# Half of the PEER layer's first products placed in its selection and gate stages, in a two-layer hybrid trunk on one core

## The chip, the cores and the metric

The kernel runs on one core of a Trainium2 chip. The metric is the time of one execution on the device in microseconds (us), as the median of the runs shown. The engines are TensorE (PE in the profile; PEld is its weight load), VectorE (DVE), ScalarE (ACT), GpSimd (POOL) and SyncE (SP), whose queue (SPq) issues the large transfers.

## What is computed

The reference is a trunk of two layers over 384 rows of 1024 elements (128 context rows, 256 latent rows). Each layer has a mixer (retention and mLSTM in layer 0, two kinds of attention in layer 1) and then a PEER channel mixer with 16384 experts, 128 first keys by 128 second keys. The mixer is the same before and after the change, so the PEER layer is what matters:

```python
q = (x @ w_q).reshape(N, PEER_HEADS, 2, PK_DIM // 2)
s = jnp.einsum("nhcd,ckd->nhck", q, sub_keys).astype(jnp.float32)
s1, i1 = lax.top_k(s[:, :, 0], PK_TOPK)
s2, i2 = lax.top_k(s[:, :, 1], PK_TOPK)
cand_s = (s1[..., :, None] + s2[..., None, :]).reshape(N, PEER_HEADS, PK_TOPK * PK_TOPK)
top_s, pos = lax.top_k(cand_s, PK_TOPK)
gate = jax.nn.softmax(top_s, axis=-1).astype(h.dtype)
act = jax.nn.gelu(jnp.einsum("thkd,td->thk", u_tab[ib], xb)) * gb
out = jnp.einsum("thk,thkd->td", act, v_tab[ib])
```

Eight heads each pick 16 of the 16384 experts for every row. A modulation (shift, scale, gate from a condition through `ada_w`) stands around each sub-layer, and a layer norm behind it.

## The kernel before

Nothing is gathered. The kernel computes all 16384 experts for all 384 rows and multiplies by a dense matrix of gates that is zero where an expert was not picked. A **key block** is the 128 experts of one first key; there are 128 of them per layer. In each layer `peer` (L1188) runs four stages, each a block of engine programs with a barrier of all engines at its end:

- `transpose_modulate` (L210) turns X, modulates it to HT and splits it into a high and a low part in the reduced fp32 format (HH, HL). SP loads the query weights ahead.
- `peer_select` (L669). TensorE makes the query products (L729, fp32) and the scores (L709); ScalarE copies them out of PSUM. VectorE finds the 16 best of each (`top16`), forms the candidates, finds the 16 best of these, and turns their places into key numbers with passes over 2048 elements in 16 bits (L825 to L829). Three transposes per 128 rows (`picks`) bring first key, second key and gate to GI. No expert is worked on in this time.
- `peer_gates` (L837). For every row t, the dense 128x128 gate matrix is a sum of outer products: a one-hot of the first keys (stationary) times a gated one-hot of the second keys, one fp32 product per row (L932). VectorE and ScalarE make the one-hots four rows at a time; ScalarE copies the result to `spread` (L981), and SP stores it in DRAM (`spread_gates`). In layer 0 the modulation of layer 1 is computed here too (L939, L922).
- `peer_experts` (L1004), a loop over the key blocks. Per block, the **hidden product** (L1088) takes 24 products of 128x384: eight slices of D times three parts (high*high, high*low, low*high). ScalarE applies gelu (L1130), VectorE multiplies by the gates (L1166) and splits the result (L1169, L1171), and the **out product** (L1104) adds 18 products of 128x512 into six banks of PSUM. U and V come in chunks of four blocks (JC = 4) by SP; for each block ScalarE makes the high parts (L1118, L1124) and VectorE the low parts (`u_lo` L1151, `v_lo` L1156). TensorE runs hidden(j+1) ahead of out(j).

The order of work on each engine is the order in which its program is written; engines meet only through semaphores:

```python
def step(it, jj, first, last):
    if not (last and jj == BODY - 1):
        if not first or jj >= 1:
            pe.wait_ge(g_done, it * BODY + jj)
        hidden(it, jj + 1)
    b = jj % 2
    pe.wait_ge(a_done, it * BODY + (jj + 1))
    pe.wait_ge(vl, it * BODY + (jj + 1))
```

## Time and profile before

| | us |
|---|---|
| median of 3 runs (lowest, highest) | 3643.89 (3641.54, 3648.51) |
| span of the profiled execution | 3646.5 |
| TensorE busy in it | 3253.8 (89%) |
| VectorE busy | 1872.8 (51%) |
| ScalarE busy | 1183.3 (32%) |
| layer 0: select, gates, experts start at | 466.6, 639.1, 874.4 |
| layer 1: select, gates, experts start at | 2227.6, 2398.9, 2554.2 |

The profiled execution is known by its span, from its first to its last instruction; the runs' own times stand in the first row, and the span lies between their median and the highest. Busy time is the time in which an engine has an instruction in it; it is an average over stages with different limits, so the table of starts is what to read it with. The clock granted to TensorE is given per stretch as a share of 2.4 GHz: 1.00 is the upper level, 0.50 is 1.2 GHz.

### The profile page before, as it was taken

To read this page: it belongs to the slowest core of one execution; us is meant where nothing else is said; L and a number is where in the kernel's file an instruction comes from. 1 tells how busy PE (TensorE), PEld (TensorE's weight loads), DVE (VectorE), ACT (ScalarE), POOL (GpSimd) and SP (SyncE) were. 2 spreads that over 40 slices of the span, in tenths; PEclk is the share of its full clock that TensorE was granted. 3 is DMA by queue.
4 is the path that set the end of the run, shared out by engine and by line. 5 is a ranking of instruction groups with operands and counts; after the bars stand their busy time and mean duration, and the time that the engine had idled before them with its cause. 6 is when DMAs were issued, how large, how long until landed. Compare 5 with 4: busy or idle time off the path is not lost. (4 is left out here: it accounts for less than half of the span.)

```text
span 3646.5 us, 46239 instructions
## 1 busy us (share of the span) xinstructions
PE 3253.8 (89%) x17304; PEld 2795.8 (77%) x17304; DVE 1872.8 (51%) x3994; ACT 1183.3 (32%) x1817; POOL 15.6 (0%) x24
## 2 busy tenths in 40 slices
PE   8995693998999999999996888556999999999997
PEld 2795392456999999999995857545999999999996
DVE  0324669664444444444445445998444444444445
ACT  0332010675322222223332331069323333333331
POOL 0000000000000000000000000000000000000000
PEclk9996896999999999999997899789999999999998
DMA  7321020765444444443431202034544444444450
GB/s 288 128 75 70 18 95 0 277 217 223 141 153 144 164 137 152 148 164 135 150 110 70 99 12 94 1 139 184 196 141 164 150 146 141 164 146 150 141 174 19
DMA packets 135421, 485.05 MB, mean 133 GB/s; under 512 B 5856, under 2 KB 105376, under 8 KB 108448
## 3 DMA queue, kind: packets, MB, share of 16 engines
q1 hardware_dynamic: 133920, 480.55, 36.9%
q10 hardware_dynamic: 1152, 3.20, 0.2%
q8 instruction: 58, 0.95, 0.1%
q0 software_dynamic: 256, 0.07, 0.0%
q14 instruction: 35, 0.29, 0.0%
HBM read 430.18 MB, written 53.61 MB: 133 GB/s over the span
## 5 line engine op out<-in xcount | busy, mean ns | idle before, releaser
L1088 PE MATMUL hidden_ps<-h_hi,u_hi 128*128 128x384 f32 x2048 | 688.7, 336 | 17.9 <-DVE u_lo L1151 17.9
L1088 PE MATMUL hidden_ps<-h_hi,u_lo 128*128 128x384 f32 x2048 | 688.9, 336 | 0.0
L1088 PE MATMUL hidden_ps<-h_lo,u_hi 128*128 128x384 f32 x2048 | 687.4, 336 | 0.0
L1104 PE MATMUL out_ps<-v_hi,act_lo 128*128 128x512 f32 x1536 | 602.7, 392 | 0.0
L1104 PE MATMUL out_ps<-v_lo,act_hi 128*128 128x512 f32 x1536 | 602.1, 392 | 0.0
L1104 PE MATMUL out_ps<-v_hi,act_hi 128*128 128x512 f32 x1536 | 597.2, 389 | 0.0
L1156 DVE TENSOR_TENSOR v_lo<-v_slot,v_hi 128x1024 fp32r<-128x1024 f32 x256 | 313.8, 1226 | 500.9 <-ACT v_hi L1124 500.9
L1124 ACT ACTIVATE v_hi<-v_slot 128x1024 fp32r<-128x1024 f32 x256 | 271.1, 1059 | 675.9 <-PE out_ps L1104 675.9
L1166 DVE TENSOR_TENSOR act<-gelu,w_ring 128x384 f32<-128x384 f32 x256 | 143.0, 558 | 620.1 <-ACT gelu L1130 620.1
L1088 PEld LDWEIGHTS hidden_ps<-h_hi,u_hi 128*128 128x128 f32 x2048 | 385.9, 188 | 27.9 <-ACT u_hi L1118 18.1
L1088 PEld LDWEIGHTS hidden_ps<-h_lo,u_hi 128*128 128x128 f32 x2048 | 385.7, 188 | 9.8
L1130 ACT ACTIVATE gelu<-hidden_ps 128x384 f32<-128x384 f32 x256 | 126.0, 492 | 802.4 <-PE hidden_ps L1088 802.4
L1088 PEld LDWEIGHTS hidden_ps<-h_hi,u_lo 128*128 128x128 f32 x2048 | 385.4, 188 | 0.0
L1104 PEld LDWEIGHTS out_ps<-v_hi,act_lo 128*128 128x128 f32 x1536 | 288.1, 188 | 60.7
L1104 PEld LDWEIGHTS out_ps<-v_lo,act_hi 128*128 128x128 f32 x1536 | 288.1, 188 | 55.4
L1104 PEld LDWEIGHTS out_ps<-v_hi,act_hi 128*128 128x128 f32 x1536 | 288.5, 188 | 54.4
L1151 DVE TENSOR_TENSOR u_lo<-u_slot,u_hi 128x1024 fp32r<-128x1024 f32 x256 | 311.7, 1218 | 19.0 <-ACT u_hi L1118 19.0
L932 PEld LDWEIGHTS spread_ps<-second_gated,first_one_hot 128*128 128x128 f32 x1536 | 192.6, 197 | 133.4 <-issue 74.7
L1118 ACT ACTIVATE u_hi<-u_slot 128x1024 fp32r<-128x1024 f32 x256 | 269.2, 1052 | 13.1 <-PEq L841 13.1
L932 PE MATMUL spread_ps<-second_gated,first_one_hot 128*128 128x128 f32 x1536 | 226.8, 293 | 39.8 <-DVE second_gated L902 32.1
L981 ACT ACTIVATE spread<-spread_ps 128x512 f32<-128x512 f32 x192 | 216.8, 1129 | 69.7 <-PE spread_ps L932 69.6
L729 PE MATMUL q_ps<-HT,peer_wq 128*128 128x128 f32 x1536 | 183.3, 282 | 5.9 <-PEq L214 5.9
(300 smaller groups left out, 3374.9 us busy)
## 6 DMA issues: line engine op xcount, KB each, us to landing
u_slot<-in_peer_u SPq DMA_DIRECT2D x64, 2048.0 KB, 8.2
v_slot<-in_peer_v SPq DMA_DIRECT2D x64, 2048.0 KB, 8.4
ada_w_ring<-in_ada_w SPq DMA_DIRECT2D x24, 2048.0 KB, 8.8
spread_gates<-spread SPq DMA_DIRECT2D x24, 2048.0 KB, 6.3
w_ring<-spread_gates SPq DMA_DIRECT2D x64, 768.0 KB, 7.0
even_w_ring<-in_even_w SPq DMA_DIRECT2D x16, 1024.0 KB, 4.9
peer_wq<-in_peer_w_q SPq DMA_DIRECT2D x8, 2048.0 KB, 17.5
odd_w_ring<-in_odd_w SPq DMA_DIRECT2D x6, 1536.0 KB, 6.5
```

The source lines that it names most:

```text
L729: mm = pe.matmul(PJ[:, g % 2, i * P:(i + 1) * P], W[:, c, k, i * P:(i + 1) * P], HT[:, k, t * P:(t + 1) * P], start=(k == 0), stop=(k == K ...
L932: mm = pe.matmul(PW[:, q % 4, k * P:(k + 1) * P], LT[:, q % RB, k, :], RT[:, q % RB, k, :], start=True, stop=True)
L981: act.activation(WS[:, g, :, 4 * k:4 * k + 4].rearrange("p j t -> p t j"), PW[:, q % 4, :].rearrange("p (t j) -> p t j", t=4), ACT.Copy).t ...
L1088: mm = pe.matmul(PH_[:, b, 0:T], u[:, b, k * P:(k + 1) * P], x[:, k, :], start=(k == 0 and n == 0), stop=(k == KB - 1 and n == 2))
L1104: mm = pe.matmul(PO[:, t, c, :], a[:, b, t * P:(t + 1) * P], x[:, b, c * CH:(c + 1) * CH], start=(first and jj == 0 and n == 0), stop=(las ...
L1118: act.activation(UH[:, jj % 2, :], U[s][:, jj % JC, :], ACT.Copy).then_inc(uh, 1)
L1124: act.activation(VH[:, jj % 2, :], V[s][:, jj % JC, :], ACT.Copy).then_inc(vh, 1)
L1130: act.activation(G[:, jj % 2, :], PH_[:, jj % 2, 0:T], ACT.Gelu_apprx_tanh).then_inc(g_done, 1)
L1151: dve.tensor_tensor(UL[:, jj % 2, :], U[jj // JC % 2][:, jj % JC, :], UH[:, jj % 2, :].bitcast(F32), ALU.subtract).then_inc(ul, 1)
L1156: dve.tensor_tensor(VL[:, jj % 2, :], V[jj // JC % 2][:, jj % JC, :], VH[:, jj % 2, :].bitcast(F32), ALU.subtract).then_inc(vl, 1)
L1166: dve.tensor_tensor(A[:, b, :].rearrange("p (g t) -> p g t", t=TG), G[:, b, :].rearrange("p (g t) -> p g t", t=TG), W[:, jj // JC, :, (jj ...
```

## The change

The peer layer is rebuilt around 64 of the 128 hidden products (`EARLY = 64`).

- `peer_select` and `peer_gates` become one block, `peer_front`. TensorE's program in it is a fixed list: 16 turns (one per head and key half) of query product, scores of the turn before, one hidden product; then 9, 3 and 3 hidden products, each followed by the `picks` of 128 rows; then 4 hidden products; then 24 turns of `gates(h)` (16 rows) and one hidden product; then 5 hidden products. ScalarE and VectorE have lists to match, with the high and low part of U for block n+2 or n+1 in each turn.
- The gelu outputs of the 64 early blocks are stored in DRAM in fours (`hidden_early`) and come back in the expert stage.
- The query product changes its form: from fp32 products of 128x128 to three parts of 128x384 with split weights (16 x 24 products). Selection goes by head and key half over all 384 rows, not by 128 rows.
- The gate products change from one fp32 product per row to three in 16 bits (the gate is split in three), 48 per `gates(h)`. Their operands come from VectorE alone, in five passes over 2048 elements (`one_hots`): the ScalarE part is gone. Keys and gates are stored twice side by side, so that each operand has pairs of neighbours; the same is done in `key_numbers`.
- Layer 1's modulation, made in layer 0, moves from the gate stage to the 16 turns: 48 pieces of four fp32 products of 128x256, whose outputs lie on partitions 0, 32, 64 and 96.
- `peer_experts` runs 32 chunks of four in the order 16, 0, 17, 1 and so on (`ORDER`): four whole blocks (hidden and out), then four blocks of which only the out product is left. All loops are written out, and tiles have fixed places in one arena.

The diff, cut to what sets order and cost (P = 128, T = 384, PH = 8, TT = 3):

```diff
+        EARLY = 64
+        SEL_N = 2 * PH
+        TAIL_N, GATE_N, LAST_N = (9, 3, 3, 4), T // 16, 5
+        assert SEL_N + sum(TAIL_N) + GATE_N + LAST_N == EARLY
...
+        def hidden_products(pe, PH_, UH, UL, HH, HL, n, uh, ul, g_done, h_done):
...
+            if n >= 2:
+                pe.wait_ge(g_done, n - 1)
+            b = n % 2
...
+        def peer_front(l, M, shared, ada):
...
+                    def query(b):
...
+                        for k in range(KB):
+                            for part, (w, x) in enumerate(((WQH, HH), (WQH, HL), (WQL, HH))):
+                                mm = pe.matmul(PQ[:, b % 2, 0:T], w[:, b % 2, k, :], x[:, k, :],
+                                               start=(k == 0 and part == 0), stop=(k == KB - 1 and part == 2))
...
+                    def mod_piece(m):
...
+                        for i in range(4):
+                            mm = pe.matmul(PR[32 * i:32 * i + 2, half % 2, 0:256], CT[:, 4 * kg + i, :], AW[:, m % SLOTS, i, :],
+                                           start=(kg == 0), stop=(kg == 1))
...
+                    def gates(h):
+                        pe.wait_ge(lr_ready, h + 1)
+                        for q in range(4 * h, 4 * h + 4):
+                            if q >= 4:
+                                pe.wait_ge(w_taken, q - 3)
+                            for k in range(4):
+                                tok = 4 * (q % 4) + k
+                                for part in range(3):
+                                    mm = pe.matmul(PW[:, q % 4, k * P:(k + 1) * P], L[:, h % 2, tok, :], R[:, h % 2, part, tok, :],
+                                                   start=(part == 0), stop=(part == 2))
+                            mm.then_inc(w_done, 1)
...
+                    for b in range(SEL_N):
+                        query(b)
...
+                        if b:
+                            scores(b - 1)
...
+                        hidden(b)
...
+                    for t, few in enumerate(TAIL_N):
+                        for _ in range(few):
+                            hidden(n)
...
+                        if t < TT:
...
+                            picks(t)
+                    for h in range(GATE_N):
+                        gates(h)
+                        hidden(n)
+                        n += 1
+                    for _ in range(LAST_N):
+                        hidden(n)
+                        n += 1
...
+                    def one_hots(h):
+                        if h >= 2:
+                            dve.wait_ge(w_done, 4 * (h - 2) + 4)
...
+                        v.mark(dve.tensor_tensor(pairs(RM[:, :, :]), each(I2), keys, ALU.is_equal))
+                        dve.tensor_tensor(pairs(L[:, h % 2]), each(I1), keys, ALU.is_equal)
+                        v.wait()
+                        for part, g in enumerate((G1, G2, G3)):
+                            ins = dve.tensor_tensor(pairs(R[:, h % 2, part]), pairs(RM[:, :, :]), each(g), ALU.mult)
+                        ins.then_inc(lr_ready, 1)
+                        dve.wait_ge(lr_ready, h + 1)
+
...
+                    for b in range(SEL_N):
+                        low_part(b + 1)
+                        if b + 2 < SEL_N:
+                            query_low(b + 2)
+                        if b:
+                            select_keys(b - 1)
+                            if b % 2 == 0:
+                                select_pairs(b // 2 - 1)
+                    n = SEL_N + 1
+                    low_part(n)
+                    select_keys(SEL_N - 1)
+                    low_part(n + 1)
+                    select_pairs(PH - 1)
+                    low_part(n + 2)
...
+                    for t in range(TT):
...
+                            key_numbers(t, c)
+                            low_part(n)
+                            n += 1
+                            key_sums(t, c)
+                            if c == 0:
+                                low_part(n)
+                                n += 1
+                    low_part(n)
+                    for t in range(TT):
+                        split_gate(t)
+                    low_part(n + 1)
+                    n += 2
+                    one_hots(0)
+                    for h in range(GATE_N):
+                        if n < EARLY + 2:
+                            low_part(n)
+                            n += 1
+                        if h + 1 < GATE_N:
+                            one_hots(h + 1)
+                    while n < EARLY + 2:
+                        low_part(n)
+                        n += 1
...
+        def peer_experts(l, M, shared, out=None):
...
+                ORDER = [c for pair in zip(range(EARLY // JC, CHUNKS), range(EARLY // JC)) for c in pair]
+                AT = {c: m for m, c in enumerate(ORDER)}
+                BLOCKS = [JC * c + j for c in ORDER for j in range(JC)]
+                PLACE = {n: o for o, n in enumerate(BLOCKS)}
 
...
+                    for o in range(N_KEYS):
+                        if o + 1 < N_KEYS and BLOCKS[o + 1] >= EARLY:
+                            hidden(BLOCKS[o + 1])
+                        outs(o)
 
```

Where it moves instructions. First VectorE in the gate stage before: per four rows one pass for the first one-hots (L899) and three for the gated ones (L902), no `u_lo`.

```order
L899 TENSOR_TENSOR first_one_hot<-CST,picks 128x512 [waits w_done_1]
L902 TENSOR_SCALAR second_gated<-CST,picks 128x128 x3
L899 TENSOR_TENSOR first_one_hot<-CST,picks 128x512 [waits w_done_1]
L902 TENSOR_SCALAR second_gated<-CST,picks 128x128 x3
L899 TENSOR_TENSOR first_one_hot<-CST,picks 128x512 [waits w_done_1]
```

VectorE now, in the middle of the gate turns. `u_lo` (L1023) is the low part of U for one block; the first row here is number 34, the second 35, the third 36, counted from 0. The five rows between are `one_hots(h)`; from h = 2 they wait for `w_done`, the end of `gates(h-2)`.

```order
L1023 TENSOR_TENSOR u_lo_2899<-u_slot_1_2896,u_hi_2898 128x1024 [waits uh_ready_1,one_hots_ready_1]
L1127 TENSOR_TENSOR second_one_hot_3040<-second_at_3044,iota_b_3050 128x2048 [waits w_done_1]
L1128 TENSOR_TENSOR first_one_hot_3039<-first_at_3043,iota_b_3050 128x2048
L1131 TENSOR_TENSOR second_gated_3041<-second_one_hot_3040,gate_hi_3045 128x2048 [waits v_step_5]
L1131 TENSOR_TENSOR second_gated_3041<-second_one_hot_3040,gate_mid_3046 128x2048
L1131 TENSOR_TENSOR second_gated_3041<-second_one_hot_3040,gate_lo_3047 128x2048
L1023 TENSOR_TENSOR u_lo_2899<-u_slot_1_2896,u_hi_2898 128x1024 [waits uh_ready_1,one_hots_ready_1]
L1127 TENSOR_TENSOR second_one_hot_3040<-second_at_3044,iota_b_3050 128x2048 [waits w_done_1]
L1128 TENSOR_TENSOR first_one_hot_3039<-first_at_3043,iota_b_3050 128x2048
L1131 TENSOR_TENSOR second_gated_3041<-second_one_hot_3040,gate_hi_3045 128x2048 [waits v_step_5]
L1131 TENSOR_TENSOR second_gated_3041<-second_one_hot_3040,gate_mid_3046 128x2048
L1131 TENSOR_TENSOR second_gated_3041<-second_one_hot_3040,gate_lo_3047 128x2048
L1023 TENSOR_TENSOR u_lo_2899<-u_slot_1_2897,u_hi_2898 128x1024 [waits uh_ready_1,one_hots_ready_1]
```

The low parts have moved in between the one-hots; low part 35 stands behind `one_hots(2)`, which waits for `gates(0)`, and so on to `one_hots(23)`.

TensorE in the gate stage before (layer 0): four rows, then one product of the modulation.

```order
L932 MATMUL spread_ps<-second_gated,first_one_hot 128x128 [waits w_taken_1,act_one_hots_1,lr_ready_1]
L932 MATMUL spread_ps<-second_gated,first_one_hot 128x128 x3
L939 MATMUL mod_row_ps<-ada_w_ring,cond_t 2x512
L932 MATMUL spread_ps<-second_gated,first_one_hot 128x128 [waits w_taken_1,act_one_hots_1,lr_ready_1]
L932 MATMUL spread_ps<-second_gated,first_one_hot 128x128 x3
L939 MATMUL mod_row_ps<-ada_w_ring,cond_t 2x512
```

TensorE now: the end of hidden product 35, `gates(1)` in four quads of 12, and the first products of hidden product 36, which wait for `u_lo` 36.

```order
L695 MATMUL hidden_ps<-h_hi_2894,u_lo_2899 128x384
L880 MATMUL spread_ps<-second_gated_3041,first_one_hot_3039 128x128 [waits w_taken_1,one_hots_ready_1]
L880 MATMUL spread_ps<-second_gated_3041,first_one_hot_3039 128x128 x11
L880 MATMUL spread_ps<-second_gated_3041,first_one_hot_3039 128x128 [waits w_taken_1]
L880 MATMUL spread_ps<-second_gated_3041,first_one_hot_3039 128x128 x11
L880 MATMUL spread_ps<-second_gated_3041,first_one_hot_3039 128x128 [waits w_taken_1]
L880 MATMUL spread_ps<-second_gated_3041,first_one_hot_3039 128x128 x11
L880 MATMUL spread_ps<-second_gated_3041,first_one_hot_3039 128x128 [waits w_taken_1]
L880 MATMUL spread_ps<-second_gated_3041,first_one_hot_3039 128x128 x11
L695 MATMUL hidden_ps<-h_hi_2894,u_hi_2898 128x384 [waits g_done_1,ul_ready_1,uh_ready_1]
L695 MATMUL hidden_ps<-h_lo_2895,u_hi_2898 128x384
```

A hidden product stands behind each `gates(h)`: number 35 + h behind `gates(h)`.

VectorE in the expert stage now, where the fourth whole block passes into out-only blocks (`hidden_ring` in place of `gelu`):

```order
L1323 TENSOR_TENSOR u_lo_2899<-u_slot_1_2897,u_hi_2898 128x1024 [waits uh_ready_1]
L1328 TENSOR_TENSOR v_lo_8756<-v_slot_1_8753,v_hi_8755 128x1024 [waits vh_ready_1]
L1345 TENSOR_TENSOR act_8758<-hidden_ring_2900,w_ring_1_8754 128x384 [waits o_done_2,w_in1_1,hidden_in0_1]
L1348 CAST act_hi_8759<-act_8758 128x384 [waits a_made_1]
L1349 TENSOR_TENSOR act_lo_8760<-act_8758,act_hi_8759 128x384 [waits v_step_6]
L1328 TENSOR_TENSOR v_lo_8756<-v_slot_1_8753,v_hi_8755 128x1024 [waits vh_ready_1]
L1345 TENSOR_TENSOR act_8758<-hidden_ring_2900,w_ring_1_8754 128x384 [waits o_done_2]
L1348 CAST act_hi_8759<-act_8758 128x384 [waits a_made_1]
L1349 TENSOR_TENSOR act_lo_8760<-act_8758,act_hi_8759 128x384 [waits v_step_6]
```

In an out-only block `u_lo` is gone, and the gates are multiplied with what came back from DRAM.

## Rows read from the trace of the kernel before

**Rows 1.** The page, part 1: busy us (share), instructions, of TensorE.

```profile
PE 3253.8 (89%) x17304; PEld 2795.8 (77%) x17304; DVE 1872.8 (51%) x3994; ACT 1183.3 (32%) x1817; POOL 15.6 (0%) x24
```

**Rows 2.** Stretches of both peer layers: length, busy us per engine, granted clock, DMA.

```profile
466.60:639.10 172.50, 105.53 (x873) 104.27 (x873) 138.70 (x652) 18.33 (x35) 0.00 (x0) 0.80 0.07 29
639.10:874.40 235.30, 217.66 (x1056) 117.12 (x1056) 140.37 (x385) 161.36 (x300) 0.00 (x0) 0.94 0.63 232
874.40:1940.00 1065.60, 1065.38 (x5376) 969.92 (x5376) 489.93 (x640) 319.81 (x384) 0.00 (x0) 1.00 0.43 147
2227.60:2398.90 171.30, 103.07 (x873) 101.81 (x873) 138.65 (x652) 18.25 (x35) 0.00 (x0) 0.80 0.07 28
2398.90:2554.20 155.30, 110.81 (x769) 95.39 (x769) 138.42 (x383) 146.40 (x288) 0.00 (x0) 0.96 0.45 190
2554.20:3619.40 1065.20, 1065.20 (x5376) 969.79 (x5376) 489.82 (x639) 319.73 (x384) 0.00 (x0) 1.00 0.42 147
```

**Rows 3.** The timeline, 888 to 898 us: start, length, engine, operation.

```profile
888.98 0.33 PE L1088 MATMUL hidden_ps<-h_hi,u_hi 128*128 128x384 f32 x1
...
893.16 0.39 PE L1104 MATMUL out_ps<-v_hi,act_hi 128*128 128x512 f32 x1
...
897.28 0.33 PE L1088 MATMUL hidden_ps<-h_hi,u_hi 128*128 128x384 f32 x1
```

**Rows 4.** Groups by line: count | busy us, mean ns | idle before.

```profile
L1151 DVE TENSOR_TENSOR u_lo<-u_slot,u_hi 128x1024 fp32r<-128x1024 f32 x256 | 311.7, 1218 | 19.0 <-ACT u_hi L1118 19.0
...
L1166 DVE TENSOR_TENSOR act<-gelu,w_ring 128x384 f32<-128x384 f32 x256 | 143.0, 558 | 620.1 <-ACT gelu L1130 620.1
...
L981 ACT ACTIVATE spread<-spread_ps 128x512 f32<-128x512 f32 x192 | 216.8, 1129 | 69.7 <-PE spread_ps L932 69.6
...
L1124 ACT ACTIVATE v_hi<-v_slot 128x1024 fp32r<-128x1024 f32 x256 | 271.1, 1059 | 675.9 <-PE out_ps L1104 675.9
```

**Rows 5.** The timeline of VectorE: selection of the keys of four rows.

```profile
485.59 0.87 DVE L775 MAX8 key_top<-scores 128x8 f32<-128x128 f32 x4 [18.84 <-ACT scores L746]
...
490.48 0.28 DVE L786 FIND_INDEX8 key_at<-key_top,scores_rest 128x8 uint32<-128x128 f32 x1
```

**Rows 6.** Groups by line: three passes over 2048 elements in 16 bits.

```profile
L825 DVE TENSOR_TENSOR is_digit<-digit_b,iota_b 128x2048 bf16<-128x2048 bf16 x12 | 27.5, 2292 | 0.4
...
L829 DVE TENSOR_REDUCE picked<-is_digit 128x128 f32<-128x2048 bf16 x12 | 27.4, 2286 | 0.4
...
L828 DVE TENSOR_TENSOR is_digit<-is_digit,key_at_b 128x2048 bf16<-128x2048 bf16 x12 | 14.7, 1224 | 0.4
```

**Rows 7.** The timeline of TensorE: query products, spread gates, modulation rows.

```profile
655.74 1.02 PE L939 MATMUL mod_row_ps<-ada_w_ring,cond_t 128*2 128x512 f32 x2
...
2311.58 7.31 PE L729 MATMUL q_ps<-HT,peer_wq 128*128 128x128 f32 x64
...
2335.93 9.09 PE L729 MATMUL q_ps<-HT,peer_wq 128*128 128x128 f32 x64
...
2455.64 1.13 PE L932 MATMUL spread_ps<-second_gated,first_one_hot 128*128 128x128 f32 x8 [0.38 <-DVE second_gated L902]
```

**Rows 8.** Stretches around an idle time of TensorE in layer 1's selection.

```profile
2319.00:2323.00 4.00, 0.00 (x0) 0.00 (x0) 3.79 (x22) 0.00 (x0) 0.00 (x0) 0.95 0.00 0
2323.00:2324.00 1.00, 0.00 (x0) 0.00 (x0) 0.97 (x4) 0.00 (x0) 0.00 (x0) 0.50 0.00 0
...
2335.00:2339.00 4.00, 4.00 (x21) 4.00 (x20) 3.90 (x4) 0.60 (x1) 0.00 (x0) 0.50 0.00 0
...
2340.00:2341.00 1.00, 1.00 (x11) 1.00 (x11) 1.00 (x1) 0.00 (x0) 0.00 (x0) 1.00 0.00 0
```

**Rows 9.** The timeline of TensorE at the start of layer 1's expert stage.

```profile
2554.66 0.52 PE L1088 MATMUL hidden_ps<-h_lo,u_hi 128*128 128x384 f32 x1
...
2557.86 0.46 PE L1088 MATMUL hidden_ps<-h_hi,u_lo 128*128 128x384 f32 x1
```

**Rows 10.** DMA issues: count, KB each, median us to landing.

```profile
u_slot<-in_peer_u SPq DMA_DIRECT2D x64, 2048.0 KB, 8.2
```

More of the change, by code:

```diff
@@ new lines, in mod_turn, with hidden @@
+                    def mod_turn(half):
+                        pe.wait_ge(row_ready, half + 1)
+                        for c in range(2):
+                            at = (half * 2 + c) * 2
+                            mm = pe.matmul(PM[:, at:at + 2], ROW[:, half % 2, c * P:(c + 1) * P], PICK[:, 0:2], start=True, stop=True)
+                        mm.then_inc(mod_turned, 1)
+                    def hidden(n):
+                        hidden_products(pe, PH_, UH, UL, HH, HL, n, uh, ul, g_done, h_done)
@@ L736, in _ @@
-                    scores(TT * NG - 1)
-                    for t in range(TT):
-                        picks(t)
+                    def gates(h):
[9 more added lines that the diff above has]
+                            mm.then_inc(w_done, 1)
@@ new lines, in _ @@
+                    scores(SEL_N - 1)
+                    if ada is not None:
+                        for half in range(halves_by(SEL_N - 2), HALVES):
+                            mod_turn(half)
+                    n = SEL_N
+                    for t, few in enumerate(TAIL_N):
[3 more added lines that the diff above has]
+                        if t < TT:
+                            if t == 0:
+                                pe.wait_ge(s_taken, SEL_N)
+                            if t == 0 and ada is not None:
+                                pe.wait_ge(mod_made, 1)
+                            picks(t)
@@ L1092, in step, with hidden @@
[L1092 to L1100 removed]
+                    def hidden(n):
+                        hidden_products(pe, PH_, UH, UL, HH, HL, n, uh, ul, g_done, h_done)
@@ L1182, in _ @@
+                    v_part(0)
+                    for o in range(N_KEYS):
+                        weigh(o)
+                        if BLOCKS[o] >= EARLY and BLOCKS[o] + 2 < N_KEYS:
+                            low_part(BLOCKS[o] + 2)
+                        if o + 1 < N_KEYS:
+                            v_part(o + 1)
                     dve.wait_ge(row_in, 32)
@@ L1204, in peer @@
[L1204 to L1210 removed]
+                base, size = nc.sbuf_base, nc.sbuf_bytes_remaining // 32 * 32 - 64
@@ new lines, in peer @@
+                arena = sb(st, "peer_memory", [P, size // 4])
+                M = Map(-(-base // 32) * 32, size)
+                HH = M.at("h_hi", 0, [P, KB, T], F32R)
+                HL = M.at("h_lo", 12288, [P, KB, T], F32R)
+                U = tuple(M.at(f"u_slot{n}", 24576 + 16384 * n, [P, JC, KB * P]) for n in range(2))
+                UH = M.at("u_hi", 57344, [P, 2, KB * P], F32R)
+                UL = M.at("u_lo", 65536, [P, 2, KB * P], F32R)
+                HG = M.at("hidden_ring", 73728, [P, 2, 4, T])
```

835 lines of the change are left out of this document (433 added, 402 removed).

## The prediction

> **What bounds the kernel now.** I read the page first: TensorE is busy for 89% of the span [rows 1]. That is an average, so next come the stretches [rows 2]. In the two expert stages (1065.6 and 1065.2 us) TensorE is never idle; VectorE works 490 us of it. In the two selections (172.5 and 171.3 us) TensorE works 106 and 103 us and VectorE 139; in the gate stages (235.3 and 155.3 us) TensorE has gaps too. The change wants to fill these gaps with expert work. The question is therefore not how much work moves, but which engine sets the pace of the merged stage, and how often TensorE waits for it. My sum is made on the profiled execution, whose span (3646.5) lies 2.6 us above the median of the runs.
>
> **What leaves the expert stage.** A hidden product starts at 888.98, the out product behind it at 893.16, the next hidden product at 897.28 [rows 3]: 4.18 and 4.12 us. 64 hidden products per layer leave: 64 x 4.18 = 267.5 us off. The 64 out-only blocks remain TensorE's: the loop from the end of one out product over v_hi (1.06) [rows 4], v_lo (1.22) and the three short passes (0.56, 0.36, 0.56 by size) to the out product two blocks later takes 4.0 us beside 4.12, so it costs 0. The cover is thin: 0.1 us more would cost 6 us per layer. U lands in 8.2 us [rows 10], and there are some 20 us between its issue and its use.
>
> **What the new front costs**, layer 1, from the start of the query products:
> - Start: high and low part of the first weights (1.06 + 1.22) before TensorE can begin, and the lower clock at first, 2.5 us lost: 5. What the clock costs is measured three times: 64 query records take 7.31 us at the upper clock and 9.09 behind an idle time [rows 7], and the scores before them lose another 1.0; hidden products step by 3.20/10 = 0.32 us at 1.2 GHz [rows 9], where 4.18/24 = 0.174 is normal, which cost the first one 1.9. So 1.9 to 3.0; I take 2.5.
> - 16 turns. TensorE: query 4.18 (24 products of 128x384, as hidden), scores 0.8, hidden 4.18: 9.16. VectorE: two low parts 2.44; keys of three 128-row tiles 4.0 (four took 485.59 to 490.76 [rows 5]); every second turn the pairs, 4.5: 8.7 on average. TensorE leads, VectorE keeps up within two turns: 147 us.
> - The tail to `gates(0)`. Now VectorE leads, since low part n must precede hidden product n. It does keys 4.0, pairs 4.5, digits and softmax about 8, twice `key_numbers` and sums (1.22 + 1.22 + 2.29 [rows 6]), and eight low parts: the first picks at about 41 us. Each further tile is 2 x 4.74 + 3 x 1.23 = 13.2, to 67. Then the gate splits, three low parts and two one-hot groups, one behind the other, and hidden product 34: 95.5 us for 19 hidden products, whose own work is 79.
> - The 24 gate turns. **This decides.** By the two lists, hidden product 35+h stands behind `gates(h)` on TensorE, and its low part stands on VectorE behind `one_hots(h+2)`, which waits for `gates(h)` to end. Nothing in that ring overlaps: gates(h), then one_hots(h+2), then u_lo 35+h, then hidden 35+h, then gates(h+1). The one-hots are 5 passes of 1.22 = 6.1 us, the low part 1.22 [rows 4], hand-overs 0.4: TensorE idles 7.7. Then hidden 4.2 and gates G. For G the trace has no 16-bit product. The bounds are fp32 records of the same shape, 7.31/64 = 0.112 us apart [rows 7], each of which streams twice: half, 0.056, to whole, 0.112, so 48 of them take 2.7 to 5.4. I take 0.08, 3.8 us, somewhat nearer the half, since the streaming halves and the weight load may not.
> - And the clock. In layer 1's selection TensorE stops at 2318.9; the granted clock is 1.00 until 2322.8 and 0.50 from 2323 [rows 8]. It works at 0.50 from 2335 to 2339 and is back at 1.00 from 2340. In a gate turn it idles for 7.7 us, longer than those 3.9 us from stop to fall, so I let each turn begin at 1.2 GHz and lose 2.5 us. Turn: 7.7 + 4.2 + 3.8 + 2.5 = 18.2. 22 turns hang in the ring (24 one-hot groups, two of them early), two do not: 22 x 18.2 + 16 = 416 us. ScalarE has 4 x 1.13 + 1.55 = 6.1 us per turn [rows 4] and hides.
> - Last five hidden products 21; then the last store and the barrier, 5.
>
> Front of layer 1: 5 + 147 + 95.5 + 416 + 21 + 5 = 689.5, where 171.3 + 155.3 = 326.6 stood [rows 2]. Net: 689.5 - 326.6 - 267.5 = **+95**.
>
> Layer 0 has the modulation besides. Two records of 512 columns take 0.95 us [rows 7], so a product of 256 columns some 0.43. Three pieces of four per turn are 5.2 us if they run one after the other, 1.3 if the four outputs on different partitions let them run together. The trace shows neither, and I take 3.2 with the small turning products (0.8) and drains within 4.0: a turn of 13.2, 16 of them 211 us. The tail is 1.5 longer. Front: 5 + 211 + 97 + 416 + 21 + 5 = 755, where 407.8 stood. Net: 755 - 407.8 - 267.5 = **+80**.
>
> The Trainium skill (TensorE: Matmul & The Clock Gate, Part 3, packing small matmuls) says that outputs placed at partitions 32j land in separate column groups and run concurrently. By that rule a turn would be 11.5 us, and the total 27 us lower; the trace of before has no such product.
>
> Sum: 3646.5 + 95 + 80 = 3821.5, less 2.6 to compare with the median: **3819 us**, slower by 175 (4.8%). A difference under 0.2%, 7 us, is about what a measurement of this kernel can't tell from none.
>
> **The rivals.**
> - *A, the clock holds.* If bursts of 8 us in 16 keep the upper clock, 44 turns lose no 2.5 us: 3819 - 110 = 3709. For it: for most of the first 4 us without work the clock was still up [rows 8]. Against: the idle time of a turn is nearly 8.
> - *B, the one-hot passes run at single rate.* The two rates stand in rows 6: 2.29 us for L825, which has an operand repeated in the innermost step, and 1.22 for L828, whose operands step by one. The new code lays pairs side by side to have the quick one, with an innermost run of only two elements. If that is not enough, each pass takes 1.07 more: 44 x 5 x 1.07 = 235, and 12 x 1.07 = 13 in `key_numbers`: 4067. The Trainium skill (VectorE: DVE Perf Modes, what auto-detection actually checks) asks for every tensor in 16 bits and a step of one; by that rule the pairs pass and the sum is the forecast's, as L825 and L828 agree with it.
> - *C, the cover holds, and the kernel gets faster.* If low part 35+h were ready when `gates(h)` ends, TensorE would run gates and hidden products without a gap, 8.0 us per turn with VectorE at 7.4 beside it: 44 x (18.2 - 8.0) = 449 less, 3370. It decides from 175/44 = 4.0 us saved per turn on. For it: u_hi and the U slot are ready long before. Against: the engine works its list in order, and `one_hots` of each turn stands before the low part in that list.
> - Between them lie the sizes: G at 0.056 or 0.112 (48 turns: -53 or +77), the clock at 1.9 or 3.0 (-26 or +22), the pieces (-27 or +30). No mixture of the low ones alone reaches 3644.
>
> **How the numbers follow.** Forecast 0.72, A 0.10, B 0.12, C 0.06. The predicted time is the forecast's. Its own bounds are 3819 - 106 = 3713 and 3819 + 129 = 3948; the range 3700 to 3950 takes in A and leaves out B and C. Slower: forecast, A, B and a rest, 0.93. Faster: C, 0.06. Same: 0.01.
>
> **What would show it.** Expert stages of 797 us each with TensorE at 100%; 9.2 us per turn in layer 1's selection; in the gate turns a period near 18 us, `hidden_ps` waiting for `u_lo`, `u_lo` following `second_gated`, `first_one_hot` waiting for `spread_ps`, passes of 1.22 us, and a granted clock that swings between 0.5 and 1 within each turn. A period near 8 would refute the ring, a clock of 1.00 there would be A, passes of 2.29 would be B, and waits for `v_lo` or `act_lo` in the out-only blocks would show that the 4.0 beside 4.12 was cut too fine.

## The result and the profile after

The change takes 3750.36 us (median of 4 runs, 3749.45 to 3755.18) where the kernel before takes 3644.7 in the same comparison (4 runs, of which the table ahead has 3): ratio 1.0296, 95% interval 1.028 to 1.0311, slower by 106 us. The forecast was 3819, slower by 175; the measured time lies in its range of 3700 to 3950, towards the lower end. The profiled execution has a span of 3748.2.

The page, part 1 (busy us and share of the span): TensorE's share went from 89% to 85% [rows 1], with a span 102 us longer.

```profile
PE 3188.6 (85%) x17496; PEld 2791.1 (74%) x17496; DVE 1906.2 (51%) x3491; ACT 1014.2 (27%) x1503; POOL 15.6 (0%) x24
```

The stretches of both peer layers, to be held against [rows 2]. Columns as there: length, then busy us (and instructions) of TensorE, its weight load, VectorE, ScalarE and GpSimd, granted clock, DMA share, GB/s. In order: selection turns, tail to `gates(0)`, gate turns, last five hidden products, the gap between the stages, the expert stage.

```profile
465.70:666.40 200.70, 194.41 (x1344) 163.34 (x1344) 129.46 (x581) 63.19 (x107) 0.00 (x0) 0.98 0.68 228
666.40:761.30 94.90, 83.81 (x467) 81.39 (x466) 81.12 (x130) 31.46 (x48) 0.00 (x0) 0.98 0.32 125
761.30:1149.10 387.80, 230.17 (x1729) 223.29 (x1729) 157.40 (x135) 81.20 (x144) 0.00 (x0) 0.71 0.28 113
1149.10:1170.10 21.00, 20.97 (x121) 20.65 (x120) 6.13 (x5) 7.21 (x10) 0.00 (x0) 1.00 0.76 269
1170.10:1178.80 8.70, 0.00 (x0) 0.00 (x0) 1.22 (x1) 1.43 (x2) 0.00 (x0) 0.80 0.64 226
1178.80:1976.90 798.10, 797.88 (x3840) 698.97 (x3840) 410.47 (x574) 227.05 (x255) 0.00 (x0) 1.00 0.46 167
...
2261.30:2409.80 148.50, 145.97 (x864) 146.00 (x865) 126.00 (x572) 54.21 (x81) 0.00 (x0) 0.98 0.38 135
2409.80:2505.10 95.30, 83.72 (x468) 81.34 (x466) 82.49 (x132) 32.90 (x51) 0.00 (x0) 0.98 0.34 130
2505.10:2893.30 388.20, 230.55 (x1730) 223.65 (x1729) 157.40 (x135) 81.20 (x144) 0.00 (x0) 0.71 0.28 113
2893.30:2914.30 21.00, 20.98 (x122) 20.66 (x120) 6.13 (x5) 7.21 (x10) 0.00 (x0) 1.00 0.74 269
2914.30:2922.70 8.40, 0.00 (x0) 0.00 (x0) 1.22 (x1) 1.43 (x2) 0.00 (x0) 0.81 0.67 236
2922.70:3721.10 798.40, 798.20 (x3840) 699.12 (x3840) 410.47 (x574) 227.02 (x255) 0.00 (x0) 1.00 0.46 167
```

The reader is to see one thing first: in the gate turns TensorE works 230 of 388 us, VectorE 157 and ScalarE 81, so no engine is full, and the granted clock is 0.71. In all other stretches but the short gap TensorE is busy 88% or more.

One gate turn, in the timelines of TensorE and VectorE (layer 0; the number in brackets is the idle time before, and what ended it as far as the profile shows):

```profile
940.49 0.66 PE L695 MATMUL hidden_ps<-h_hi,u_hi 128*128 128x384 f32 x1 [7.16 <-issue]
947.54 2.85 PE L880 MATMUL spread_ps<-second_gated,first_one_hot 128*128 128x128 bf16 x48
...
950.43 1.23 DVE L1127 TENSOR_TENSOR second_one_hot<-second_at,iota_b 128x2048 bf16<-128x2048 bf16 x1 [10.04 <-PE spread_ps L880]
951.57 1.22 DVE L1128 TENSOR_TENSOR first_one_hot<-first_at,iota_b 128x2048 bf16<-128x2048 bf16 x1
...
954.98 1.22 DVE L1131 TENSOR_TENSOR second_gated<-second_one_hot,gate_lo 128x2048 bf16<-128x2048 bf16 x1
956.23 1.23 DVE L1023 TENSOR_TENSOR u_lo<-u_slot,u_hi 128x1024 fp32r<-128x1024 f32 x1
...
957.56 0.66 PE L695 MATMUL hidden_ps<-h_hi,u_hi 128*128 128x384 f32 x1 [7.17 <-issue]
```

And the waits of VectorE in layer 0's gate turns (in total, times, longest):

```profile
DVE second_one_hot L1127 <- PE spread_ps L880: 216.6, 22, 10.1
```

This is the ring: gates end at 950.39, VectorE starts the one-hots at 950.43, five passes step by 1.14, the low part ends at 957.46, the hidden product starts at 957.56, the next gates at 964.62. Each member starts within 0.1 us of the end of the one before. For TensorE's 7.17 us the profile names no releaser ("issue"): that it waits for `u_lo` is read from the list and from the low part's end 0.10 us ahead of it, and the first experiment tests it. The period is 16.4 us at first and within 0.02 of 17.07 from the seventh turn on. The clock in that turn:

```profile
952.00:954.00 2.00, 0.00 (x0) 0.00 (x0) 2.00 (x3) 0.00 (x0) 0.00 (x0) 0.85 1.11 467
954.00:956.00 2.00, 0.00 (x0) 0.00 (x0) 2.00 (x2) 0.00 (x0) 0.00 (x0) 0.50 0.92 393
...
958.00:962.00 4.00, 4.00 (x14) 4.00 (x14) 0.00 (x0) 0.00 (x0) 0.00 (x0) 0.50 0.02 4
962.00:964.00 2.00, 2.00 (x9) 2.00 (x8) 0.00 (x0) 0.00 (x0) 0.00 (x0) 0.59 0.00 0
964.00:965.00 1.00, 1.00 (x12) 0.84 (x11) 0.00 (x0) 0.19 (x1) 0.00 (x0) 1.00 0.00 0
```

A mean of 0.85 over 952 to 954, between 1.00 and 0.50, puts the fall at 953.4, 3.0 us after TensorE stops at 950.39. The clock is back only when the hidden product is nearly done. That product takes 7.06 us to the next gates; at a clock of 1.00 it takes 4.24 (below).

### The profile page after: what moved, and what is told of

The parts are those of the page before. It is cut to its first block and busy times, and to the rows that moved or that the text cites. A ratio compares the mean times of both kernels' runs of the same rounds, so it can differ in the third digit from the quotient of the medians.

```text
span 3748.2 us, 42291 instructions
## 1 busy us (share of the span) xinstructions
PE 3188.6 (85%) x17496; PEld 2791.1 (74%) x17496; DVE 1906.2 (51%) x3491; ACT 1014.2 (27%) x1503; POOL 15.6 (0%) x24
## 5 line engine op out<-in xcount | busy, mean ns | idle before, releaser
L695 PE MATMUL hidden_ps<-h_hi,u_hi 128*128 128x384 f32 x2048 | 753.1, 368 | 355.5 <-issue 337.9
L695 PE MATMUL hidden_ps<-h_lo,u_hi 128*128 128x384 f32 x2048 | 738.3, 360 | 0.0
L695 PE MATMUL hidden_ps<-h_hi,u_lo 128*128 128x384 f32 x2048 | 738.1, 360 | 0.0
L695 PEld LDWEIGHTS hidden_ps<-h_hi,u_hi 128*128 128x128 f32 x2048 | 428.4, 209 | 372.0 <-issue 364.4
L953 ACT ACTIVATE hidden_ring<-hidden_ps 128x384 f32<-128x384 f32 x128 | 62.8, 491 | 899.7 <-PE hidden_ps L695 899.6
L1127 DVE TENSOR_TENSOR second_one_hot<-second_at,iota_b 128x2048 bf16<-128x2048 bf16 x48 | 58.8, 1225 | 433.6 <-PE spread_ps L880 433.6
L1345 DVE TENSOR_TENSOR act<-gelu,w_ring 128x384 f32<-128x384 f32 x128 | 71.5, 558 | 304.0 <-ACT gelu L1309 304.0
L1023 DVE TENSOR_TENSOR u_lo<-u_slot,u_hi 128x1024 fp32r<-128x1024 f32 x132 | 161.5, 1225 | 106.0 <-ACT u_hi L946 102.0
L1309 ACT ACTIVATE gelu<-hidden_ps 128x384 f32<-128x384 f32 x128 | 63.0, 492 | 399.3 <-PE hidden_ps L695 399.3
L1349 DVE TENSOR_TENSOR act_lo<-act,act_hi 128x384 fp32r<-128x384 f32 x256 | 142.9, 558 | 8.9
L946 ACT ACTIVATE u_hi<-u_slot 128x1024 fp32r<-128x1024 f32 x132 | 138.6, 1051 | 0.0
```

Source lines behind the costliest of these rows:

```text
L695: mm = pe.matmul(PH_[:, b, 0:T], u[:, b, k * P:(k + 1) * P], x[:, k, :], start=(k == 0 and part == 0), stop=(k == KB - 1 and part == 2))
L946: act.activation(UH[:, n % 2, :], U[n // JC % 2][:, n % JC, :], ACT.Copy).then_inc(uh, 1)
L953: act.activation(HG[:, m % 2, j, :], PH_[:, n % 2, 0:T], ACT.Gelu_apprx_tanh).then_inc(g_done, 1)
L1023: dve.tensor_tensor(UL[:, n % 2, :], U[n // JC % 2][:, n % JC, :], UH[:, n % 2, :].bitcast(F32), ALU.subtract).then_inc(ul, 1)
L1127: v.mark(dve.tensor_tensor(pairs(RM[:, :, :]), each(I2), keys, ALU.is_equal))
L1309: act.activation(G[:, n % 2, :], PH_[:, n % 2, 0:T], ACT.Gelu_apprx_tanh).then_inc(g_done, 1)
```

## The experiments

The rivals in them: the ring's order; the amount of VectorE's work; the transfers and ScalarE; the clock; and, for the terms that came out otherwise, the modulation pieces and the gap between the stages.

**Low part first.** One line moves every low part by one place in VectorE's list.

```diff
                     low_part(n + 1)
-                    n += 2
+                    low_part(n + 2)
+                    n += 3
                     one_hots(0)
```

> Edit: one more low part of U ahead of the first one-hots, so that low part 35+h stands ahead of one_hots(h+2), which waits for gates(h), and no longer behind it. Same instructions, same buffers. Theory (the ring of gates, one-hots, low part, hidden product, one behind the other, makes the turn of 17.0 us): the ring is cut, one-hots of turn h+2 are made while TensorE works at hidden product 35+h; VectorE then sets the pace with five passes 1.14 apart, one low part of 1.2 and waits, 7.2 to 7.6 us, beside TensorE's 2.86 + 4.2 = 7.1. 44 turns lose 9.5 us each: 3750 - 418 = 3332 (3310 to 3360), faster than the kernel before; granted clock near 1.00 in the gate turns, idle time of TensorE before a hidden product under 1 us. Rival 1 (VectorE's amount of work, ScalarE's copies or the stores of the gates set the turn, whatever the order): 3750, period 17. Rival 2 (with the ring gone the transfers set the pace: per four turns U 11.0, two stores of 6.3, one of 4.7 one behind the other, 28.3 us, 7.1 per turn): no other total, but turns that wait for u_slot or for stores.

Measured: 3307.78 us, ratio to the kernel before 0.9076 (0.9061 to 0.9092). The period is 7.13 us. Windows of the gate turns of layer 0 up to the end of `gates(23)`, then of two of them, and VectorE's and TensorE's timeline there:

```profile
756.50:923.20 166.70, 164.50 (x1707) 159.09 (x1705) 158.03 (x137) 80.44 (x143) 0.00 (x0) 1.00 0.64 256
...
795.10:809.40 14.30, 14.08 (x145) 13.63 (x145) 13.96 (x13) 6.81 (x14) 0.00 (x0) 1.00 0.45 189
...
802.26 1.23 DVE L1127 TENSOR_TENSOR second_one_hot<-second_at,iota_b 128x2048 bf16<-128x2048 bf16 x1 [0.27 <-PE spread_ps L880]
...
806.34 2.85 PE L880 MATMUL spread_ps<-second_gated,first_one_hot 128*128 128x128 bf16 x48
...
808.06 1.23 DVE L1023 TENSOR_TENSOR u_lo<-u_slot,u_hi 128x1024 fp32r<-128x1024 f32 x1
809.23 1.23 DVE L1127 TENSOR_TENSOR second_one_hot<-second_at,iota_b 128x2048 bf16<-128x2048 bf16 x1
```

With the hidden product behind `gates(23)` it is 171 us for the products and passes that took 388 (756.5 to 927.3 in this trace): TensorE and VectorE are both full (14.08 and 13.96 of 14.30), where VectorE had waited 10 us per turn. The one-hots still begin as `gates` end. But the low part that they used to hold up now stands ahead of them, and is done at 809.29, as the gates end at 809.19. So it was the order, not the amount of work, nor ScalarE or the transfers (the DMA share rises from 0.28 to 0.64, and no engine waits for a transfer in these turns). Rival C of the prediction had this state right; it had the wrong kernel.

**Gates alone, hidden products behind them.** The same work, unmixed.

```diff
                     for h in range(GATE_N):
                         gates(h)
-                        hidden(n)
-                        n += 1
-                    for _ in range(LAST_N):
+                    for _ in range(GATE_N + LAST_N):
                         hidden(n)
                         n += 1
```

(and alike on ScalarE and VectorE; SP issues the stores in a row)

> Edit: the 24 hidden products of the gate turns move behind the last gates (24 gates, then 29 hidden products); all else, the amount of work too, as in the change. Theory: without a hidden product in the turn the ring has two members only, and these overlap by the two buffers of one-hots: 24 periods of 5.8 + 0.4 = 6.2 us, 149 us, and 5 for four low parts, then 29 x 4.16 = 121: 275 us where 24 turns and five products take 409: 134 less per layer, 3482 in all (3450 to 3520). Serial work would then beat the merged turns. Granted clock about 0.5 in the gates, and about 45% TensorE busy. Rival (a turn's one-hots and gates cost 10 us one behind the other whatever stands beside them): 24 x 10 + 121 = 361, 3654.

Measured: 3451.28 us, 0.9467 (0.9451 to 0.9483), 299 less than the change where 268 was expected. The gates' period settles at 5.8, VectorE without a gap:

```profile
800.00:899.00 99.00, 61.20 (x824) 57.92 (x822) 97.81 (x85) 41.35 (x70) 0.00 (x0) 0.84 0.46 192
```

The clock is 0.84, not the 0.5 I expected, though TensorE works 62% of the time, in bursts of mostly 3 to 5 us. Work done one stage after the other beats the merged turns of the change, and the merged turns in the right order beat both.

**Filling the idle time.** Extra products into a bank that nobody reads.

```diff
                         gates(h)
+                        for _ in range(36 if h < GATE_N - 2 else 0):
+                            pe.matmul(FP[:, 0:T], HH[:, 0, 0:P], HH[:, 1, :], start=True, stop=True)
                         hidden(n)
```

> Edit: behind gates(h), for the first 22 turns, 36 products of 128x384 on fixed operands into a bank that nobody reads (6.2 us of extra TensorE work per turn, some 7 with the rest of the wait). Theory (TensorE idles 7.17 us per turn for VectorE, and the 2.9 us by which a hidden product there is longer than 4.16 are the lower clock): the extra work hides in the idle time, the clock stays at 1.00, the hidden product takes 4.3: 44 x 2.8 = 123 less, 3627 (3615 to 3645), with more work in it. Rival 1 (the hidden product is slow for another reason, say its operands' bank or port): 3750. Rival 2 (TensorE is on the path there): 44 x 6.2 = 273 more, 4023.

Measured: 3630.94 us, 0.9958 (0.9944 to 0.9972): with some 278 us of useless work added (44 times 36 products, 0.1755 us apart), it is 119 us faster than the change. One turn, window and timeline:

```profile
1001.90:1016.20 14.30, 13.44 (x109) 12.99 (x109) 6.99 (x6) 3.39 (x6) 0.00 (x0) 1.00 0.87 349
...
1008.81 6.50 PE L919 MATMUL fill_ps<-h_hi 128*128 128x384 f32 x36
1016.17 0.41 PE L695 MATMUL hidden_ps<-h_hi,u_hi 128*128 128x384 f32 x1 [0.86 <-issue]
```

At a clock of 1.00 the hidden product takes 4.24 to the next gates, and the turn 14.3. That prices the clock: 7.06 - 4.24 = 2.8 us per turn, some 120 in all. The 7.2 us from the gates' end to the hidden product stay, filled or not: they are the ring.

**One pass more in the one-hots**, on the change.

```diff
+                        v.seq(dve.tensor_tensor(pairs(RM[:, :, :]), each(I2), keys, ALU.is_equal))
                         v.mark(dve.tensor_tensor(pairs(RM[:, :, :]), each(I2), keys, ALU.is_equal))
```

> Edit: the first pass of one_hots is made twice, one behind the other (1.14 us and a short wait, 1.2 to 1.4). Theory (ring: every pass of the one-hots stands in each of 44 turns): 44 x 1.3 = 57 more, 3807 (3800 to 3820). Rival (the wait before a hidden product is for ScalarE's high part, copies or transfers): 0 to 5 more.

Measured: 3762.74 us, 1.0323 (1.0306 to 1.034): 12 more, not 57. My expectation fails, and by its numbers the rival's "0 to 5" does nearly as well. The timeline and a window of one turn tell why:

```profile
999.60:1016.70 17.10, 8.67 (x73) 8.37 (x73) 8.22 (x7) 3.38 (x6) 0.00 (x0) 0.80 0.00 0
...
1005.39 2.85 PE L880 MATMUL spread_ps<-second_gated,first_one_hot 128*128 128x128 bf16 x48
1016.67 0.66 PE L695 MATMUL hidden_ps<-h_hi,u_hi 128*128 128x384 f32 x1 [8.43 <-issue]
```

TensorE does idle 8.43 instead of 7.17, so the pass stands in the ring. But the clock in the turn is 0.80 instead of 0.70, and the hidden product takes 5.79 instead of 7.06. The clock gave back what the pass took, and the turn is again 17.07: from `gates(0)` to `gates(23)` it is 382.9 and 383.6 us in the two layers, where the change has 380.9 and 381.3. The pass has to be priced where the clock can't answer:

**Filling and one pass more**, with 36 filling products:

> Edit: e3 (36 products that fill TensorE's idle time) and e4 (first pass made twice) together. With e4 alone the turn stayed at 17.07 us, though TensorE's idle time grew from 7.16 to 8.43. Theory (each pass does stand in the ring, and in e4 the clock gave its 1.26 us back: the hidden product took 5.95 instead of 7.2): with the clock held at 1.00 by the filling, the pass costs what it takes, 14.3 + 1.27 = 15.5 per turn, 44 x 1.27 = 56 over e3, 3687 (3680 to 3695). Rival (something else with a period of its own ends each turn, and passes are free): 3631.

Measured: 3761.5 us, 1.0318 (1.0301 to 1.0336): 131 more than filling alone, so the step expected didn't come, nor did the rival's nothing. The turn is 17.1 (17.09 to 17.12 in this trace), nearly the same for the third time:

```profile
1002.00:1003.00 1.00, 0.39 (x2) 0.42 (x3) 0.51 (x1) 0.00 (x0) 0.00 (x0) 0.97 0.04 16
1003.00:1006.00 3.00, 3.00 (x12) 3.00 (x11) 0.00 (x0) 0.00 (x0) 0.00 (x0) 0.50 0.00 0
...
1019.70 0.41 PE L695 MATMUL hidden_ps<-h_hi,u_hi 128*128 128x384 f32 x1 [2.12 <-issue]
```

The filling ends 2.12 us before the hidden product starts, and the clock is down for 3.4 us just behind that gap. 44 turns x 1.55 us of clock and 44 x 1.27 of the pass are 124 of the 131. To tell this from a turn that is held by something else, 8 more filling products:

> Edit: as the run of filling and doubled pass together, with 44 products that fill instead of 36. There 2.12 us of idle time were left before each hidden product (0.86 in the run with filling alone), the clock fell behind it, the hidden product took 6.0 us and the turn 17.07, not 15.5. Theory (the pass costs its 1.27 in the ring, and the 1.6 above it is the clock, which the last 2 us of idle time let fall): with 0.8 us of idle time left the clock stays at 1.00, turn 15.5, 44 x 1.55 = 68 less than with 36, 3693 (3685 to 3700). Rival (the turn is held at 17.07 by something that no work of TensorE changes): 3762.

Measured: 3693.9 us, 1.0135 (1.0118 to 1.0152), 63 more than filling alone and 68 less than with 36. The idle time left is 0.74, the clock 1.00, the turn 15.5:

```profile
1012.50:1028.00 15.50, 14.77 (x117) 14.32 (x117) 8.22 (x7) 3.39 (x6) 0.00 (x0) 1.00 0.00 1
```

48 passes of 1.27 are 61 of the 63. So each pass costs its full time in the ring, and nothing but the clock made the turn of 17.1 with 36: more work of TensorE shortened it. For the doubled pass alone the same follows from the 5.79 in its timeline, not from a run of its own.

**One pass more with the low part first.**

> Edit on e1: the first pass of one_hots is made twice. Theory (in e1 VectorE has 7.05 us of work per turn beside TensorE's 7.06, so that VectorE sets the pace as soon as it gets more, while TensorE's idle time of 1.2 us per turn leaves the clock up, as 0.86 us did): period 7.13 to 8.35, 46 x 1.22 = 56 more than e1, 3364 (3355 to 3375). Rival 1 (VectorE runs ahead there and the pass hides): 3308. Rival 2 (the idle time lets the clock fall in each turn): up to 2 us more per turn, 3450.

Measured: 3360.95 us, 0.9227 (0.9211 to 0.9242), 53 more than with the low part first alone; period 8.20, clock 1.00:

```profile
802.40:810.60 8.20, 7.13 (x72) 6.83 (x72) 8.13 (x8) 3.39 (x6) 0.00 (x0) 1.00 0.68 286
```

Without the ring VectorE sets the pace by its work, and 1.1 us of idle time per turn leave the clock up.

**Modulation pieces in a row.** Here a term of my sum was off.

```diff
-                            mm = pe.matmul(PR[32 * i:32 * i + 2, half % 2, 0:256], ...
-                                           start=(kg == 0), stop=(kg == 1))
+                            mm = pe.matmul(PR[0:2, half % 2, 0:256], ...
+                                           start=(kg == 0 and i == 0), stop=(kg == 1 and i == 3))
```

> Edit on the change: the four products of a modulation piece write the same two partitions, one behind the other, and are summed there, instead of partitions 0, 32, 64 and 96. In the change a piece takes 0.43 us. Theory (outputs on the four groups of partitions run side by side, where two records of 512 columns took 0.95 us one behind the other): each piece takes four times 0.43, 1.7 us, 48 x 1.3 = 62 more in layer 0's selection, 3812; a turn there goes from 11.8 to 15.7. Rival (a product of two rows and 256 columns is short in itself, and the place doesn't matter): 3750.

Measured: 3812.51 us, 1.0456 (1.0439 to 1.0474), 62 more than the change, as expected. A turn of layer 0's selection goes from 11.94 to 15.7 us. One piece (four fp32 products, of two records each) of the change, then one of this kernel, in TensorE's timeline:

```profile
508.71 0.61 PE L849 MATMUL mod_row_ps<-ada_w_ring,cond_t 128*2 128x256 f32 x8
```

```profile
505.21 1.89 PE L849 MATMUL mod_row_ps<-ada_w_ring,cond_t 128*2 128x256 f32 x8
```

Counted to the start of the query product behind it (509.25 and 507.03), a piece takes 0.54 us in the change and 1.82 here: outputs on four groups of partitions do run side by side.

**No wait for the last stores**, on the kernel with the low part first.

```diff
                     spill(EARLY // 4 - 1)
-                    for s in range(2):
-                        sp.wait_ge(hg_out[s], 16 * (EARLY // 8))
...
-                    load_hidden(0)
-                    load_hidden(1)
+                    for s in range(2):
+                        sp.wait_ge(M.hg_out[s], 16 * (EARLY // 8))
+                        load_hidden(s)
```

> Edit on e1: the front stage no longer waits for the landing of its last two stores of early hidden products; the expert stage waits for them ahead of its loads into the same buffers. Theory (the last store is issued as the last early hidden product ends, and 8.4 us pass to the next stage's first instructions, most of them its landing): TensorE's idle time between the stages falls from 9.2 to 3 to 4.5 us, 5 to 6 per layer, 10 to 12 in all, 3297 (3294 to 3301). Rival (the barrier itself, or loading code, takes these us): 3308.

Measured: 3298.68 us, 0.9049 (0.9034 to 0.9064), 9.1 less. TensorE's gap between the stages, 9.2 us before, in layer 1:

```profile
2470.22 0.66 PE L695 MATMUL hidden_ps<-h_hi,u_hi 128*128 128x384 f32 x1 [3.20 <-PEq L706]
```

The barrier alone is some 3 us; the rest was the landing of one store. The two gaps shrink by 5.6 and 6.0 us, 11.6 in all, of which 9.1 come off the time. Of the rest, 1.6 is in the expert stages (0.8 longer each): their first products run at a clock of 0.50 for 5.5 and 5.9 us, where it was 3.6. Where the last us went wasn't found.

**The gate in two parts**, on the kernel with the low part first.

```diff
-                        for part, g in enumerate((G1, G2, G3)):
+                        for part, g in enumerate((G1, G2)):
...
-                                for part in range(3):
+                                for part in range(2):
```

> Edit on e1: the gate is split in two parts instead of three; four passes per one_hots and 32 products per gates(h). The third part of the gate, what is left of it behind the first two, is left out. Theory (in e1 TensorE has 2.86 + 4.2 = 7.06 us of work per turn and VectorE 5.8 + 1.25 = 7.05; both are the bound, with a period of 7.13): TensorE 1.9 + 4.2 = 6.1, VectorE 4.65 + 1.25 = 5.9, period 6.15: 46 x 0.97 = 45 less than e1, 3263 (3255 to 3275). Rival (a transfer or ScalarE sets e1's period of 7.1): 3308.

Measured: 3258.92 us, 0.8939 (0.8924 to 0.8954), 49 less; period 6.12. Work and period fall together, so there the turn is bound by the two full engines.

**The three together.**

> Edit: low part first, no wait for the last stores at the end of the front stage, and the gate in two parts (its third part is left out). Theory (the three touch different stretches, so they add up): 3307.8 - 9.1 - 48.9 = 3250 (3245 to 3255). Rival (they share a wait, the last gates' stores being closer to the stage's end with shorter turns): up to 9 us are lost again, 3259.

Measured: 3249.08 us, 0.8914 (0.8899 to 0.8929), as the sum says. It leaves out the third part of the gate; of the kernels with the gate in full, the one without the wait at the end is the fastest (3298.68).

**A thinner cover in the out-only blocks**, on the latter.

```diff
+                        if n < EARLY:
+                            v.seq(dve.tensor_copy(AH[:, b, :], A[:, b, :]))
                         v.seq(dve.tensor_copy(AH[:, b, :], A[:, b, :]))
```

> Edit on the run without the wait at the end: in the 64 out-only blocks of each expert stage the high part of the gated products is made twice (0.36 us and a wait, some 0.4). Theory (in out-only blocks the loop of v_hi, v_lo and the three short passes takes 3.8 to 4.0 us beside an out product of 4.12, and what is longer than that stands on the path): 4.2 to 4.4 us per block where 4.12 to 4.13 are now, 128 x 0.2 = 25 more, 3324 (3309 to 3335). Rival (two buffers hide it, as VectorE still has 1.4 us without work per block): 3299.

Measured: 3321.61 us, 0.9113 (0.9098 to 0.9128), 22.9 more: 0.18 us per out-only block for a pass of 0.39. The mean step of two out products in a row goes from 4.13 to 4.31 us. VectorE still has 1.0 to 1.5 us without work in each:

```profile
3130.25 1.23 DVE L1328 TENSOR_TENSOR v_lo<-v_slot,v_hi 128x1024 fp32r<-128x1024 f32 x1 [1.55 <-ACT v_hi L1300]
...
3132.38 0.36 DVE L1350 CAST act_hi<-act 128x384 fp32r<-128x384 f32 x1
...
3134.36 1.23 DVE L1328 TENSOR_TENSOR v_lo<-v_slot,v_hi 128x1024 fp32r<-128x1024 f32 x1 [1.02 <-ACT v_hi L1300]
```

It is the length of the loop that counts there, not the share of time in which an engine works. The two buffers don't hide it. 0.2 of the pass was free.

## Why the prediction was right, and where its sizes were off

**Direction and mechanism.** The ring named in the prediction is what the trace shows and what one moved line removes: 443 us between 3750.4 and 3307.8. The forecast put 449 on it (rival C). That these two lie so close is partly luck: a turn lost 10.2 us by the forecast (18.2 to 8.0) and 9.9 by the traces (17.07 to 7.13), with both of its ends put 1 us too high. Without the ring the same work is 9.2% faster than the kernel before.

**Experts.** 267.5 off per layer, so 798.1 and 797.7 were forecast; 798.1 and 798.4 were measured. Out-only blocks cost nothing, and the cover is as thin as said: a pass of 0.39 more costs 0.18 per block.

**Selection.** Layer 1: 152 forecast (start and 16 turns), 148.5 measured. Layer 1 turns take 9.02, forecast 9.16. Layer 0: 216 forecast, 200.7 measured. **This step failed in size:** I put 3.2 us per turn on three modulation pieces, between 1.3 and 5.2. They take 1.6 (0.54 each); a turn is 11.94 us, the mean of 14 (485.38 to 652.49), 13.2 forecast. The run with the pieces in a row shows the other bound, 5.5 per turn. The rule of the Trainium skill (TensorE: Matmul & The Clock Gate, Part 3, packing small matmuls), that outputs placed at partitions 32j run concurrently, gave a turn of 11.5, and the trace agrees with it but for 0.4. I had a rule before me that bore on exactly this case, and took the middle.

**Tail.** 97 and 95.5 forecast, 94.9 and 95.3 measured, and this is luck in part. The terms named for the first `picks` (4.0, 4.5, 8, 2 x 4.74 and 8 x 1.22) add up to 36, not to the 41 that stands there. They came at 44.4 and 44.8, the last ones at 71.0 and 71.4 (67 forecast), and the stretch behind them was 24 us, not 28.5.

**Gate turns.** 416 forecast, 387.8 and 388.2 measured, which is 56 of the 73 us between my sum (3821.5) and the span (3748.2). **Here the sum's largest terms were mis-sized.** By its terms:

- Idle time 7.7 forecast, 7.17 measured. Passes of 1.22 us step by 1.14 when they follow one another, so that the five take 5.8 us with the hand-over to the low part, not 6.1; the two hand-overs between the engines take 0.14 together, not 0.4.
- The gates 3.8 forecast, 2.85 measured. That is 48 products 0.056 us apart, 2.7, and 0.16 for the end of the last one. It is the lower bound from [rows 7]: a weight load for each product (98 ns, 48 of them) delays none. The Trainium skill (TensorE: Matmul & The Clock Gate, Part 1) states 56 ns between 16-bit products of this size, which the prediction had not weighed; the trace agrees.
- The clock 2.5 forecast, 2.8 measured. This term was the least certain and came out close, but by luck: the loss isn't a constant of the turn. It was 1.55 with the doubled pass alone, and as much with 36 filling products besides.

Turn 18.2 forecast, 17.07 measured.

**The gap between the stages.** 5 forecast for the last store and the barrier, 8.7 and 8.4 measured: the store of the last four gelu outputs is issued after the last hidden product and lands some 5 us later, and the barrier comes behind it.

The largest difference left is 3.2 us less between layer 0's last out product and layer 1's selection (284.4 against 287.6), which no term spoke of.

**The sum as a whole.** It is 69 us above the time measured, so that a change of 175 was forecast and 106 came. The two terms that no row had measured, G and the pieces, both came out at or near their lower bounds; with -53 and -27 for them the sum would have been 3739.

**Readings that don't hold.** The clock in layer 1's selection [rows 8] fell at 2322.6, not 2322.8: a mean of 0.95 over 4 us, between 1.00 and 0.50, is 0.4 us of 0.50. From stop to fall it was 3.7 us, not 3.9, which changes no term. Half of the 0.95 us for two records of 512 columns is 0.48, not 0.43, so the bounds for three pieces were 1.4 and 5.7; and by the sum's own terms 1.3 for the pieces gives a turn of 11.3, not 11.5.

**The rivals.** A, the clock holds: false here (0.71 in the gate turns). It does hold at idle times of 1.1 us or less. B, passes at single rate: false, 1.22 us with an innermost run of two elements. C: false for this kernel, true for the one with the low part first, with the numbers given (8.0 forecast per turn, 7.13 measured with the shorter gates and passes).

## What to carry to other kernels

When two stages are merged, write down for each engine's list what stands ahead of the item that another engine waits for. If that item stands behind a wait for the consumer's own previous step, the merged stage is a ring, and its period is the sum of its members, not their maximum; TensorE at 59% and VectorE at 41% of the same stretch, each waiting for the other, is its mark in a profile. The cure was one item moved one place earlier, with no buffer added.

When an experiment adds work to a path and the time doesn't answer, look at the granted clock before calling the work hidden: hold the clock first, then price the pass.

## What the runs showed of the hardware

- Turns whose TensorE work (8.6, 9.9 and 15.0 us) and idle time (8.4, 7.2 and 2.1 us) differ widely came out at 17.07, 17.07 and 17.1 us, at granted clocks of 0.80, 0.70 and 0.90. In each the clock's fall and rise stood where they made up the difference. Turns of 14.3 and 15.5 us, at 1.00, did not do so. Which rule of the clock makes the three equal was not settled.
- The time from TensorE's stop to the fall was not constant: 3.0 us in the change's turn, 4.9 with the doubled pass (stop at 1008.2, fall at 1013.2), 2.4 with filling and the doubled pass (stop at 1000.5, fall at 1002.9, 0.3 us after work had begun again). Idle times of 0.74, 0.86 and 1.1 us per turn let it stay up.
- ScalarE's copy of the spread gates, 512 elements per partition in each kernel, took 1129 ns before [rows 4] and takes 603 now, where it is written four neighbours at a time instead of with a step of 32 elements (and read from PSUM with a step instead of in order). It is on no path here. The two kernels differ in more than that, and it was not tried by itself, so the cause is not shown.

```profile
L975 ACT ACTIVATE spread<-spread_ps 128x512 f32<-128x512 f32 x192 | 98.4, 603 | 0.0
```
